# A fused gMLP and attention layer on eight cores: the output projection as Strassen's seven products

**Profiler page.** How to read it: one execution, slowest core, us unless ns; L and a number is a source line. 1 busy time by engine, 2 the same in 40 slices (tenths; PEclk the granted TensorE clock), 3 DMA queues, 4 the chain that set the end, 5 groups by cost and what they waited for, 6 DMA issues and landing times.

```text
span 206.9 us, 2749 instructions; the slowest of 8 cores (205.0 to 206.9 us)
## 1 busy us (share of the span) xinstructions
PE 198.7 (96%) x1010; PEld 166.8 (81%) x1010; DVE 144.7 (70%) x250; ACT 116.2 (56%) x218; POOL 46.5 (22%) x44
## 2 busy tenths in 40 slices
PE   7899999999999999999999999999999999999970
PEld 6599888988888878888888888788888788888860
DVE  0678398999988998697599979849624835452423
ACT  4368374738999459935995774395305561411120
POOL 1003000005900900402039926666000000000000
PEclk9999999999999999999999999999999999999996
DMA  5999798296050860000852205891058202323203
GB/s 107 272 286 295 232 306 286 55 276 207 2 105 6 218 182 0 0 3 13 209 183 51 55 2 104 204 235 68 0 78 226 101 3 101 101 101 105 101 0 101
DMA packets 14428, 25.78 MB, mean 125 GB/s; under 512 B 1408, under 2 KB 4544, under 8 KB 14416
## 3 DMA queue, kind: packets, MB, share of 16 engines
q1 hardware_dynamic: 13840, 24.55, 42.9%
q0 software_dynamic: 288, 0.60, 1.7%
q10 hardware_dynamic: 288, 0.46, 0.7%
HBM read 22.99 MB, written 2.62 MB: 124 GB/s over the span
## 4 chain that ended last, share of the span: by engine, by line
PE 93%; DMA 3%; DVE 1%; SPq 0%; issue 0%; ACT 0%; DVEq 0%
PE wide L447 21%; PE proj_a L447 21%; PE proj_b L447 21%; PE wide L511 6%; PE wide L575 4%; PE pv L613 4%; PE pv L514 3%; DMA wq_raw<-in_w_in 3%; PE proj_a L511 2%; PE wide L514 2%; PE wide L491 2%; PE wide L441 2%; PE pv L447 1%; PE pv L441 1%; PE pv L495 1%; PE wide L495 1%
## 5 line engine op out<-in xcount | busy, mean ns | idle before, releaser
L447 PE MATMUL wide<-ring,yt 128*128 128x512 f32 (+1 forms) x216 | 44.7, 367 | 0.0
L447 PEld LDWEIGHTS wide<-ring,yt 128*128 128x128 f32 x216 | 37.2, 189 | 6.8 <-DVE ring L1035 0.3
L447 PE MATMUL proj_b<-ring,xt 128*128 128x512 f32 x144 | 35.6, 394 | 0.0
L1035 DVE TENSOR_TENSOR ring<-ring_raw,ring 128x1024 fp32r<-128x1024 f32 x24 | 29.8, 1260 | 8.1 <-ACT ring L698 7.9
L447 PE MATMUL proj_a<-ring,xt 128*128 128x512 f32 x144 | 35.2, 393 | 0.0
L447 PEld LDWEIGHTS proj_a<-ring,xt 128*128 128x128 f32 x144 | 26.6, 188 | 5.4
L447 PEld LDWEIGHTS proj_b<-ring,xt 128*128 128x128 f32 x144 | 26.5, 188 | 5.3
L698 ACT ACTIVATE ring<-ring_raw 128x1024 fp32r<-128x1024 f32 x24 | 24.4, 1051 | 7.9 <-DMA ring_raw<-in_w_out 7.8
L372 POOL TENSOR_SCALAR_AFFINE_SELECT probs_t<-probs_t 128x512 fp32r<-128x512 f32 x16 | 14.6, 931 | 38.5 <-ACT probs_t L698 35.1
L839 ACT ACTIVATE squares_out<-wide 128x512 f32<-128x512 f32 (+1 forms) x9 | 4.9, 548 | 27.1 <-PE wide L447 27.1
L511 PE MATMUL wide<-xt,wq 128*128 128x512 f32 x54 | 15.3, 392 | 0.0
(11 more groups left out here) (155 smaller groups left out, 338.9 us busy)
## 6 DMA issues: line engine op xcount, KB each, us to landing
ring_raw<-in_w_in SPq DMA_DIRECT2D x16, 512.0 KB, 7.2
ring_raw<-in_w_out SPq DMA_DIRECT2D x8, 512.0 KB, 6.4
wq_raw<-in_w_in SPq DMA_DIRECT2D x6, 384.0 KB, 11.7
xt_raw<-in_x_turned SPq DMA_DIRECT2D x7, 320.0 KB, 9.0
xs<-in_x_rows SPq DMA_DIRECT2D x4, 512.0 KB, 5.4
out<-xs SPq DMA_DIRECT2D x7, 256.0 KB, 2.7
wq_raw<-in_w_in SPq DMA_DIRECT2D x6, 128.0 KB, 6.3
ws_raw<-in_w_spatial SPq DMA_DIRECT2D x1, 512.0 KB, 15.2
```

Of the source, the lines that this page charges most:

```text
L447: ins = pe.matmul(target, stationary(part), moving(w), start=(first and part == 0 and w == 0), stop=(last and part == 1))
L1035: dve.tensor_tensor(ring_part(ring, g, i, 1), ring_part(ring_raw, g, i, 1), ring_part(ring, g, i, 0).bitcast(F32), ALU.subtract).then_inc( ...
```

**Timings so far.**

| | us |
|---|---|
| median of 3 runs | 213.65 (213.56 to 214.06) |
| span of the profiled execution, slowest core | 206.9 (cores: 205.0 to 206.9) |
| TensorE busy | 198.7 (96%) |
| VectorE busy | 144.7 (70%) |
| ScalarE busy | 116.2 (56%) |
| GpSimd busy | 46.5 (22%) |

**Reference program.**

```python
y = jnp.concatenate([y_a, y_b], axis=-1) @ w_out     # (4096 x 1024) @ (1024 x 1024)
return x + rms_norm(y, post_g)                       # rms over the 1024 columns of a token
```

**Patch.** The output projection is computed in pairs of blocks: with the four blocks and the quarters of `w_out` as 2 x 2 matrices, seven products of sums of factors replace eight. Two of the summed weights, for products 5 and 7, are made in DRAM (a copy of one quarter, then a transfer that adds another), two, for products 6 and 4, on VectorE; the sums of the token factors are made on VectorE, as are the sums of the products. The weights of the products lie in places of the ring and in free memory. Blocks 1, 3 and 0 are not added to `x` on VectorE: `x` is copied to the output beforehand, ScalarE scales the block, and a transfer of GpSimd's queue adds it. Block 2, the last one, is finished as before. Core of the diff:

```diff
+    w_sums = {j: nc.dram_tensor(f"w_sum_{j}", [KH * P, HALF], F32, kind="Internal") for j in (5, 7)}
...
+        PRODUCTS = [(1, 0), (1, 1), (7, 0), (7, 1), (6, 0), (6, 1), (5, 0), (5, 1), (2, 0), (4, 0), (4, 1), (3, 0),
+                    (3, 1), (2, 1)]
...
+        W_QUARTERS = {(r, c): wo_rows[:, KH * (2 - r):KH * (3 - r), HALF * (c - 1):HALF * c]
+                      for r in (1, 2) for c in (1, 2)}
...
+        PIECES = [(1, HALF, D, (5, 0)), (3, HALF, D, (5, 1)), (0, 0, HALF, (2, 0)), (1, 0, HALF, (4, 0)),
+                  (3, 0, HALF, (4, 1)), (0, HALF, D, (3, 0)), (2, HALF, D, (3, 1)), (2, 0, HALF // 2, (2, 1)),
+                  (2, HALF // 2, HALF, (2, 1))]
+        FINISHED = PART_ORDER = (1, 3, 0, 2)
+        OUT_CHUNKS = [(u, a, e) for u, a, e, _ in PIECES if u == 2]
+        DIRECT = (2, 8)
...
+                if (g, i) == (U, PAIRS - 1):
+                    sp.dma_start(w_sums[5].ap(), W_DRAM[1, 1]).then_inc(w_copied, 16)
+                    sp.dma_start(w_sums[7].ap(), W_DRAM[2, 2]).then_inc(w_copied, 16)
...
+                sp.dma_start(out[t], x_rows[t + 1]).then_inc(out_seeded, 16)
...
+            sp.wait_ge(w_used, PAIRS * ZB + 1)
+            load_w(6, (1, 1))
+            sp.wait_ge(w_used, PAIRS * ZB + 2)
+            load_w_sum(7)
+            sp.wait_ge(w_used, PAIRS * ZB + 3)
+            load_w(4, (2, 2))
+            sp.wait_ge(w_used, PAIRS * ZB + 4)
+            load_w_sum(5)
+            sp.wait_ge(attended, OWN)
+            sp.dma_start(xs[:, 0, :], x_rows[3]).then_inc(x_in, 16)
+            sp.wait_ge(w_used, PAIRS * ZA + 3)
+            load_w(2, (2, 1))
+            sp.wait_ge(multiplied, nth(1, 1) + 1)
+            load_w(6, (2, 1))
+            sp.wait_ge(multiplied, nth(7, 1) + 1)
+            load_w(7, (2, 2))
...
+            def add_w(j):
+                pool.wait_ge(w_copied, 32)
+                pool.dma_start(w_sums[j].ap(), W_DRAM[1, 2], accum_op=ALU.add, max_dma_last_dim=8192).then_inc(w_added[j], 16)
...
+            pool.wait_ge(out_seeded, 48)
+            for t in (1, 3, 0):
+                pool.wait_ge(y_scaled, FINISHED.index(t) + 1)
+                pool.dma_start(out[t], y_gained[:, t, :], accum_op=ALU.add).then_inc(out_added[t], 16)
...
+            def multiply(j, p, target, columns, first):
+                for k in range(KH):
+                    if p == 0 and k % 2 == 0:
+                        wait_w_lo(pe, j, k // 2)
+                    for part, w in ((0, 0), (0, 1), (1, 0)):
+                        ins = pe.matmul(target, factor(j, p, part)[:, k, :], (w_hi, w_lo)[w][j][:, k, columns],
+                                        start=first and k == part == w == 0, stop=k == KH - 1 and part == 1,
+                                        skip_group_check=not first)
+                    if (j, p, k) == (1, 1, 1):
+                        turn_y(2)
+                        turn_y(3)
+                ins.then_inc(multiplied, 1)
+            def project_y():
+                whole = slice(0, HALF)
+                for j, p in PRODUCTS:
+                    wait_factor(pe, j, p)
+                    if j == 1:
+                        multiply(j, p, first_banks[p], whole, True)
+                    elif j == 7:
+                        if p == 1:
+                            pe.wait_ge(proj_read, OWN * ZA)
+                        multiply(j, p, step_banks[p], whole, True)
+                    elif j == 6:
+                        if p == 1:
+                            pe.wait_ge(proj_read, OWN * ZA)
+                        multiply(j, p, sum_banks[p], whole, True)
+                    elif j == 5:
+                        pe.wait_ge(sums_summed, p + 1)
+                        multiply(j, p, sum_banks[p], whole, False)
+                    elif j == 4:
+                        pe.wait_ge(steps_summed, p + 1)
+                        multiply(j, p, step_banks[p], whole, False)
+                    elif j == 3:
+                        pe.wait_ge(y_summed, p + 1)
+                        multiply(j, p, sum_banks[p], whole, False)
+                    else:
+                        pe.wait_ge(first_copied, p + 1)
+                        if p == 0:
+                            multiply(j, p, first_banks[p], whole, False)
+                        else:
+                            early, last = slice(0, HALF // 2), slice(HALF // 2, HALF)
+                            pe.wait_ge(y_summed, SUMMED.index(3) + 1)
+                            multiply(j, p, early_bank[:, early], early, True)
+                            multiply(j, p, first_banks[p][:, last], last, False)
...
+            def scale_y(t):
+                act.wait_ge(rstd_y_set, FINISHED.index(t) + 1)
+                act.wait_ge(y_gained_set, LAST_PIECE[t] + 1)
+                copy(y_gained[:, t, :], y_gained[:, t, :], rstd_y[:, t:t + 1]).then_inc(y_scaled, 1)
...
+            square_y(3)
+            square_y(4)
+            scale_y(1)
+            square_y(5)
+            scale_y(3)
+            square_y(6)
+            scale_y(0)
+            square_y(7)
+            square_y(8)
...
+            def sum_w(j, half):
+                if half == 0:
+                    if j == 6:
+                        wait_w_in(dve, 5, 3)
+                        wait_w_in(dve, 4, 3)
+                    else:
+                        wait_w_in(dve, 2, 3)
+                        wait_w_summed(dve, 6, 1)
+                tiles = slice(2 * half, 2 * half + 2)
+                left, right = {6: (5, 4), 4: (4, 2)}[j]
+                dve.tensor_tensor(w_raw[j][:, tiles, :], wo_raw[:, left, tiles, :], wo_raw[:, right, tiles, :],
+                                  ALU.add).then_inc(wo_summed, 1)
+            def split_w(j, c):
+                tiles = slice(2 * c, 2 * c + 2)
+                wait_w_hi(dve, j, c)
+                if j == 5 and c == 0:
+                    wait_w_summed(dve, 6, 1)
+                if j == 6 and c == 0:
+                    dve.wait_ge(w_used, PAIRS * (ZA + 1))
+                dve.tensor_tensor(w_lo[j][:, tiles, :], w_raw[j][:, tiles, :], w_hi[j][:, tiles, :].bitcast(F32),
+                                  ALU.subtract).then_inc(wo_lo_set, 1)
...
+            def sum_factor(j, p):
+                a, b = 2 * p, 2 * p + 1
+                wait_place(dve, j, p)
+                target = factor_raw(j, p)
+                if j == 7:
+                    dve.wait_ge(b_gated, b + 1)
+                    ins = dve.tensor_tensor(target, q_t[:, a, :, :], q_t[:, b, :, :], ALU.subtract)
+                elif j == 5:
+                    dve.wait_ge(y_turned, b + 1)
+                    dve.wait_ge(factor_hi_set, HI_ORDER.index((4, p)) + 1)
+                    dve.wait_ge(b_gated, b + 1)
+                    ins = dve.tensor_tensor(target, turned_y(b), q_t[:, b, :, :], ALU.subtract)
+                elif j == 6:
+                    wait_summed(dve, 5, p)
+                    ins = dve.scalar_tensor_tensor(out=target, in0=factor_raw(5, p), scalar=-1.0, in1=q_t[:, a, :, :],
+                                                   op0=ALU.mult, op1=ALU.subtract)
...
+            def factor_lo(j, p):
+                dve.wait_ge(factor_hi_set, HI_ORDER.index((j, p)) + 1)
+                if j in (5, 6):
+                    wait_summed(dve, {5: 6, 6: 3}[j], p)
+                dve.tensor_tensor(factor(j, p, 1), unsplit(j, p), factor(j, p, 0).bitcast(F32),
+                                  ALU.subtract).then_inc(factor_lo_set, 1)
...
+            def sum_steps(p):
+                dve.wait_ge(multiplied, nth(7, p) + 1)
+                dve.wait_ge(first_copied, p + 1)
+                dve.tensor_tensor(product_sum[:, p, 0, :], step_banks[p], first_product[:, p, :],
+                                  ALU.add).then_inc(steps_summed, 1)
+            def sum_sums(p):
+                dve.wait_ge(multiplied, nth(6, p) + 1)
+                dve.wait_ge(first_copied, p + 1)
+                dve.tensor_tensor(product_sum[:, p, 1, :], sum_banks[p], first_product[:, p, :],
+                                  ALU.add).then_inc(sums_summed, 1)
+            def sum_y(o):
+                t, a, e, product = PIECES[o]
+                p = t // 2
+                dve.wait_ge(multiplied, nth(*product) + 1)
+                if product[0] == 4:
+                    dve.wait_ge(sums_summed, p + 1)
+                    source, other = step_banks[p], product_sum[:, p, 1, :]
+                elif product[0] == 5:
+                    dve.wait_ge(steps_summed, p + 1)
+                    source, other = sum_banks[p], product_sum[:, p, 0, :]
+                elif product[0] == 3:
+                    source, other = sum_banks[p], first_product[:, p, :]
+                else:
+                    source, other = early_bank[:, a:e], first_product[:, p, a:e]
+                dve.tensor_tensor(y_gained[:, t, a:e], source, other, ALU.add).then_inc(y_summed, 1)
...
+            sum_w(4, 0)
+            sum_w(4, 1)
```

(161 more changed lines are left out.)

286 lines of the change are left out of this document (181 added, 105 removed).

**Outcome.** New time over old: 1.0108, so slower.

The changed kernel takes 216.42 us (median of 8 runs, 214.83 to 217.18), the kernel before 214.17 us beside it: ratio 1.0108, 95% interval 1.0089 to 1.0127. It is slower by 2.3 us, 1.1%, where 3.4 us less were forecast.

What follows compares the result with a forecast made beforehand. TensorE was taken as the bound in the output projection; -5.5 us of matmuls, +0.6 us of stalls and +1.5 us of tail gave -3.4 us, so 210.3 us; predicted 210.5 us, range 208.7 to 213.7.

Steps and rivals of the forecast that it cites:

- the granted clock: Whole program: the prediction had no term for it and took TensorE's pace from the profile, 0.231 us a matmul.
- The gain of 5.5 us on TensorE: Output projection: Strassen's form needs 168 matmuls, 24 fewer at 0.231 us each, so -5.5 us on the path.
- VectorE stays 1 to 3 us ahead, with 0.6 us of stalls: Output projection: despite added sums and passes VectorE leads TensorE from first product to last; 0.6 us allowed for hand-over stalls.
- The tail longer by 1.5 us: After the last matmul: block 2 ends about 1.3 us later, block 0's adding transfer takes 5.4 us; put at +1.5 us.
- The strongest way to slower: Adding transfers take twice as long, VectorE falls behind: 4 us of stalls, 4 us in the tail, about 216 us; slower 0.13.

**Why the prediction was wrong.**

The kernel was forecast at 210.5 us (208.7 to 213.7), 3.4 us under before, and measured 2.3 us over it (216.42 against 214.17 us). Two steps failed: the price of the tail, put at +1.5 us and measured at +4.2 us, and the granted clock, put at nothing, with the work ahead of the stage ending 4.1 us later. Against the 5.5 us won on TensorE either alone would have left the kernel slightly faster; together they make it slower. The tail is the main cause, as it is the one that an experiment shows: with its adding transfers turned into plain stores, and nothing else changed, the kernel took 211.08 us in place of 214.65 us on a chip where before takes 214.2 us.

**The gain of 5.5 us on TensorE: right.** 24 of 192 matmuls fewer at 0.231 us. With the clock at full speed, the output projection took 39.6 us from first to last matmul in place of 45.1 us.

**VectorE stays 1 to 3 us ahead, with 0.6 us of stalls: right in what it does to the time, not in the size of the lead.** The extra passes over weights and factors fit in beside TensorE; VectorE waited 2.5 us for a product in the middle of the stage, and no gap in TensorE's timeline shows, so even the allowance was not needed. But a factor of product 5 was ready only 0.1 us before TensorE began with it (180.09 against 180.18 us). That no stall came of it was in part luck.

**The tail longer by 1.5 us: this step failed.** It is longer by 4.2 us (10.5 us in place of 6.3 us). The prediction looked at when block 0's adding transfer ends and gave it the 5.4 us of a load of that size. The last scaling of block 2 was in fact less late than forecast, 0.8 us in place of 1.3 us (2.4 us after the last matmul, where before has 1.6 us). What was left out is that the adding transfers share the 16 DMA engines with block 2's own stores: those landed in 5.5 to 6.4 us in place of 2.7 us, and the last of them ends the program. With the three adding transfers turned into plain stores, at the same places of the same queue (these blocks then lack x), the stores landed in 2.5 to 2.7 us and the tail was 6.8 us. With the scaling and adding of these blocks put back on VectorE instead, on a chip where the clock stayed at 1.00 until the last matmul, the stores were quick, but VectorE was late and the tail was 10.0 us. Strassen's order finishes four blocks within the last five products, and something has to carry that. This step alone would have missed the forecast: on that chip the changed kernel without its two weight sums was 1.3 us faster than before (206.97 against 208.2 us) and not 3.4 us.

**A step that the prediction put at nothing: the granted clock.** It took TensorE's pace as given, from a profile at a clock of 0.99, which was not that of the timed runs. In those the clock of before falls to 0.81 in stretches as well. The changed kernel has more of them ahead of the output projection, which starts at 162.8 us in place of 158.7 us, after matmuls that are the same. That 4.1 us comes from two profiles of different measurements; with both kernels on one chip it was 2.0 us on the slowest cores (160.7 us against 158.7 us) and 0.8 us on the other die, and there the changed kernel took 214.65 us against 214.2 us. So how much of the 2.3 us is the clock is not settled. One additional stretch follows the copies of x to the output near 102 us: with them the clock over 110 to 120 us was 0.84 to 0.90 on all eight cores of the changed kernel, in before 1.00; without them, and with plain stores, it was 1.00 on all eight cores and the kernel took 207.34 us where before takes 213.96 us. That run changed the stores and the copies together and was on another chip than the run with the stores alone, so what the copies cost was not measured. How the traffic leads to the lower clock was not shown either: on the chip where before takes 208.2 us the same copies brought no stretch. What brings on the other stretches stays open.

The Trainium skill, "TensorE: Matmul & The Clock Gate", section "Seeing it yourself", tells of a limiter that takes a die to 13/16 of the clock when three or more of its cores run dense matmuls. The level agrees with this case, 13/16 = 0.8125 and 0.81 in the rows. That it would hold as long as the load lasts does not agree with the profiled executions: at 196 us the clock was back at 1.00 with the same matmuls going on, and in the profile of 208.17 us the kernel before stayed at 0.99.

**The strongest way to slower, as the prediction put it,** had the adding transfers take twice as long, and they took 1.6 times (8.7 us against 5.4), but also VectorE behind at each hand-over, which did not happen. That its 216 us are close to the measured 216.42 us is luck; they were met by other terms: -5.5 us on TensorE, +4.2 us of tail, +4.1 us ahead of the stage.

Ruled out: the two weight sums in DRAM. Without them the kernel took 214.67 us, with them 214.65 us on the same chip.

**What to carry to other kernels.**

A transfer off the critical path still takes the DMA engines from the stores that are on it: list all that is in flight while the last stores land, and take an adding transfer at more than twice the time of a plain one (8.7 us against 3.1 us here for 512 KB, each beside two more of its kind). When an order of work makes all results ready at the end, price the finishing of all of them there, not that of the last one alone. Before a gain of a few per cent on TensorE is counted, check that the profile's span and clock belong to the timed runs (here 206.9 us and 0.99 beside 213.65 us did not).

**What the runs showed of the hardware.**

- An adding transfer of 512 KB from SBUF to DRAM, one of three within 5 us, landed in 5.1 to 9.5 us (median 8.7 us on the slowest core), a plain one at the same place of the same queue in 2.9 to 3.6 us. While the adding ones ran (in the kernel without the weight sums, 40 slices from 196 to 208 us) full engines moved 218 GB/s in most slices; the plain stores of the kernel that adds on VectorE ran at 287 to 410 GB/s in their full slices of the same stretch. The Trainium skill, "DMA: Bandwidth & Descriptors", section "Rules for kernel authors", says that the accumulate reads its destination and writes it later, which agrees with the lower rate; the rows do not show the read by itself.

The adding transfers, core 5:

```profile
DMA  9998999999999998997998899400000000000000
GB/s 218 218 218 164 205 218 218 218 218 218 205 219 219 218 218 177 218 191 181 249 294 270 324 406 311 150 27 0 0 0 0 0 27 0 0 0 0 0 0 0
```

The plain stores, core 1:

```profile
DMA  9100000399991000001999990000000000000000
GB/s 396 55 0 0 0 0 0 123 396 382 410 396 41 0 0 0 0 0 41 348 396 331 331 287 14 0 0 0 0 0 0 0 0 27 0 0 0 0 0 0
```

- Chips differ by more than the change: the same kernel before took 208.2 us on one and 214 us on two others, at clocks of 0.99 and of 0.95 to 0.98.
- The clock fell to 0.81 for 4 to 20 us at a time on both dies, and came back to 1.00 each time while the matmuls went on. On the 214-us chips the first such stretch began between 13 and 16 us and ended between 25 and 33 us in both kernels, where their instructions are the same.
